# Attention heads of a hybrid decoder layer issued one at a time on TensorE instead of in pairs

**Profile.** One profiled execution on the slowest core, in us unless ns is written; L12 is line 12 of the kernel. 1 busy time (PEld: TensorE's weight loads), 2 busy tenths in 40 slices (PEclk: granted clock), 3 DMA queues, 4 the chain that ended last, 5 costly groups with the idle time before them and its releaser, 6 DMA issues.

```text
span 1393.2 us, 16211 instructions
## 1 busy us (share of the span) xinstructions
PE 1274.1 (91%) x6657; PEld 649.9 (47%) x6657; DVE 455.1 (33%) x832; ACT 351.8 (25%) x588; POOL 48.7 (3%) x74
## 2 busy tenths in 40 slices
PE   5999999999996999999889999989999989899987
PEld 4887799888775333333233333323333323233332
DVE  4767677677765121121111121111121111112111
ACT  4655666455532111111101111101111101011110
POOL 3000001021300000000000000000000000000000
PEclk9999999999997999999999999999999999999999
DMA  8454355344493999999999999999999999999996
GB/s 260 144 181 155 116 182 182 142 134 156 139 370 152 405 421 420 421 421 422 421 422 421 421 421 421 421 421 421 422 421 422 421 421 421 421 421 421 421 421 259
DMA packets 87457, 470.30 MB, mean 338 GB/s; under 512 B 7573, under 2 KB 7649, under 8 KB 38225
## 3 DMA queue, kind: packets, MB, share of 16 engines
q1 hardware_dynamic: 85584, 464.02, 82.6%
q0 software_dynamic: 1792, 5.18, 1.4%
HBM read 468.12 MB, written 1.05 MB: 337 GB/s over the span
## 4 chain that ended last, share of the span: by engine, by line
DMA 49%; PE 42%; DVE 4%; SPq 2%; ACT 2%; issue 1%; DVEq 0%; ACTq 0%
DMA freed<-in_w_gate_up 19%; DMA raw<-in_w_gate_up 15%; PE pu L588 15%; PE pt L958 11%; DMA beyond_rows<-in_w_gate_up 8%; DMA work<-in_w_gate_up 6%; PE pu L626 5%; PE pb L971 4%; SPq L458 2%; PE pt L652 1%; PE pt L809 1%; ACT w_hi L1072 1%; PE pa L821 1%; DVE w_lo L1392 1%; PE pb L903 1%
## 5 line engine op out<-in xcount | busy, mean ns | idle before, releaser
L958 PE MATMUL pt<-freed,xeT 128*64 128x512 f32 x848 | 202.3, 603 | 24.6 <-DMA freed<-in_w_gate_up 24.2
L588 PE MATMUL pu<-w_hi,part_a 128*128 128x512 f32 x512 | 168.2, 401 | 7.3 <-DVE w_lo L1392 5.4
L958 PE MATMUL pt<-raw,xeT 128*64 128x512 f32 x600 | 143.7, 603 | 17.8 <-DMA raw<-in_w_gate_up 17.5
L1392 DVE TENSOR_TENSOR w_lo<-raw,w_hi 128x2048 fp32r<-128x2048 f32 x56 | 128.7, 2317 | 50.3 <-ACT w_hi L1072 50.3
L1800 DVE TENSOR_SCALAR gm<-pt 128x256 f32<-128x256 f32 x64 | 27.2, 425 | 324.3 <-PE pt L958 321.1
L958 PEld LDWEIGHTS pt<-freed,xeT 128*64 128x64 f32 x848 | 52.8, 136 | 145.9 <-issue 73.9
L1818 DVE SCALAR_TENSOR_TENSOR d_parts<-pb,g_row,d_parts 128x512 fp32r<-128x512 f32 x32 | 24.0, 751 | 269.7 <-ACT d_parts L1347 269.7
L588 PEld LDWEIGHTS pu<-w_hi,part_a 128*128 128x128 f32 x512 | 97.8, 191 | 30.2 <-issue 8.0
L1072 ACT ACTIVATE w_hi<-raw 128x2048 fp32r<-128x2048 f32 x56 | 105.8, 1908 | 23.0 <-PE pu L588 20.5
L971 PE MATMUL pb<-freed,actT 128*64 128x512 f32 x448 | 102.9, 598 | 0.1
L588 PE MATMUL pu<-w_lo,part_a 128*128 128x512 f32 x256 | 101.2, 395 | 0.0
(11 more groups left out here) (286 smaller groups left out, 1463.3 us busy)
## 6 DMA issues: line engine op xcount, KB each, us to landing
freed<-in_w_gate_up SPq DMA_DIRECT2D x106, 1024.0 KB, 26.9
raw<-in_w_gate_up SPq DMA_DIRECT2D x75, 1024.0 KB, 26.9
freed<-in_w_down SPq DMA_DIRECT2D x56, 1024.0 KB, 26.9
raw<-in_w_in SPq DMA_DIRECT2D x40, 1024.0 KB, 5.2
beyond_rows<-in_w_gate_up SPq DMA_DIRECT2D x38, 1024.0 KB, 27.0
raw<-in_w_down SPq DMA_DIRECT2D x36, 1024.0 KB, 27.1
work<-in_w_gate_up SPq DMA_DIRECT2D x19, 1024.0 KB, 26.8
gate_s<-in_w_gate_up SPq DMA_DIRECT2D x18, 1024.0 KB, 26.9
```

The lines of the kernel that those rows point to most:

```text
L588: last_mm = pe.matmul(dst, stat_parts[a], move_parts[b], start=first and q == 0, stop=last and q == 2)
L958: mm = pe.matmul(pt[ROWS * b:ROWS * (b + 1), u, :], xe[:, s, :], rows[:, at:at + N], start=False, stop=s == KD - 1, skip_group_check=True)
L1392: dve.tensor_tensor(w_lo[:, g % RING, :, :], raw[:, g % RAW, :, :], w_hi[:, g % RING, :, :], ALU.subtract).then_inc(lo_ready, 1)
```

**Old kernel.**

- median of 3 runs: 1395.03 us (1392.41 to 1395.59)
- profiled execution: its own time: 1395.03 us
- profiled execution: span: 1393.2 us
- TensorE matmul busy: 1274.1 us (91%)
- VectorE busy: 455.1 us (33%)
- ScalarE busy: 351.8 us (25%)
- chain that ended last: DMA 49%, PE 42%, DVE 4%

**Reference program.**

```python
h = rms_norm(x, ln1_w)
proj = h @ w_in                          # (256, 10272)
q, k, v = heads of proj                  # 16 heads of 64
gate_logits = proj[..., COL_DT:].reshape(b, l, 2, 1024)
q, k = rms_norm(q, q_norm_w), rms_norm(k, k_norm_w)
s = q @ k.T * 64 ** -0.5                 # for each head, 256 x 256
s = where(k_pos <= q_pos, s, NEG_INF)
attn = (softmax(s) @ v) @ w_o_attn
ssd = ssd_mixer(...) @ w_o_ssd
gates = sigmoid(gate_logits + gate_b)
x = x + (gates[:, :, 0] * attn + gates[:, :, 1] * ssd) @ w_out
x = x + moe_ffn(rms_norm(x, ln2_w), ...) # 32 experts, top 4
```

**Modification.** The scores, values and turns go head by head. `scores` and `values` take a head, not a pair of heads, with the waits per head. In the loop, step hd issues the scores of head hd, turns the probabilities of head hd-2, multiplies the values of head hd-3, and then runs one gate quarter. Before, step m issued the scores of heads 2m and 2m+1, the values of heads 2m-4 and 2m-3, and then twice a gate quarter followed by the turn of one head of pair m-1. The instructions are the same ones, and the programs of the other engines are untouched.

```diff
--- before.py
+++ after.py
@@ -707,18 +707,16 @@
             product(5)
 
 
-            def scores(m):
-
-                if m == 0:
+            def scores(hd):
+                m, r = divmod(hd, 2)
+                if hd == 0:
                     pe.wait_ge(turn_hi, TURNS[("k", 1)] + 2)
                     pe.wait_ge(decay_ready, 1)
-                else:
-                    pe.wait_ge(scores_read, 2 * m)
-                halves = [(r, slice(HD * r, HD * (r + 1))) for r in range(2)]
-                for r, rows in halves:
-                    pe.matmul(pt[:, r, 0:P], qT[rows, m, 0:P], kT[rows, m, 0:P], start=True, stop=True)
-                for r, rows in halves:
-                    pe.matmul(pt[:, r, P:3 * P], qT[rows, m, P:T], kT[rows, m, :], start=True, stop=True).then_inc(scores_out, 1)
+                if hd >= 2:
+                    pe.wait_ge(scores_read, hd - 1)
+                rows = slice(HD * r, HD * (r + 1))
+                pe.matmul(pt[:, hd % 2, 0:P], qT[rows, m, 0:P], kT[rows, m, 0:P], start=True, stop=True)
+                pe.matmul(pt[:, hd % 2, P:3 * P], qT[rows, m, P:T], kT[rows, m, :], start=True, stop=True).then_inc(scores_out, 1)
 
             def turn_probs(hd):
                 pe.wait_ge(probs_ready, hd + 1)
@@ -729,21 +727,19 @@
                     mm = pe.transpose(pa[:, P * q:P * (q + 1)], pr[:, P * (0, 1, 2)[q]:P * (q + 1)], ident[:, :])
                 mm.then_inc(probs_turned, 1)
 
-            def values(m):
-
-                pe.wait_ge(pt_ready, 2 * m + 2)
-                if m == 0:
+            def values(hd):
+                m, r = divmod(hd, 2)
+                pe.wait_ge(pt_ready, hd + 1)
+                if hd == 0:
                     pe.wait_ge(v_ready, 2)
-                else:
+                if r == 0 and m >= 1:
                     pe.wait_ge(o_lo, m)
-                heads = [(slice(HD * r, HD * (r + 1)), slice(HD * (2 * m + r), HD * (2 * m + r + 1)), w(PT + 3 * P * r, 3 * P))
-                         for r in range(2)]
-                for rows, cols, p_t in heads:
-                    pe.matmul(pb[rows, 0:P], v_sb[:, 0, cols], p_t[:, 0:P], start=True, stop=True)
-                for rows, cols, p_t in heads:
-                    pe.matmul(pb[rows, P:T], v_sb[:, 0, cols], p_t[:, P:2 * P], start=True, stop=False)
-                for rows, cols, p_t in heads:
-                    pe.matmul(pb[rows, P:T], v_sb[:, 1, cols], p_t[:, 2 * P:3 * P], start=False, stop=True).then_inc(pv_out, 1)
+                p_t = w(PT + 3 * P * (hd % 2), 3 * P)
+                rows = slice(HD * r, HD * (r + 1))
+                cols = slice(HD * hd, HD * (hd + 1))
+                pe.matmul(pb[rows, 0:P], v_sb[:, 0, cols], p_t[:, 0:P], start=True, stop=True)
+                pe.matmul(pb[rows, P:T], v_sb[:, 0, cols], p_t[:, P:2 * P], start=True, stop=False)
+                pe.matmul(pb[rows, P:T], v_sb[:, 1, cols], p_t[:, 2 * P:3 * P], start=False, stop=True).then_inc(pv_out, 1)
 
             def gate_product(r, q):
 
@@ -753,16 +749,15 @@
                 g = FIRST_SLAB[n] + q // 2
                 slab_product(g, 2 * (n % 2), hT, 4 * (q // 2), q < 2, q >= 2, [q % 2])
 
-            for m in range(HEADS // 2 + 2):
-                if m < HEADS // 2:
-                    scores(m)
-                if m >= 2:
-                    values(m - 2)
-                for r in range(2):
-                    if m < HEADS // 2:
-                        gate_product(*divmod(2 * m + r, 4))
-                    if 1 <= m <= HEADS // 2:
-                        turn_probs(2 * (m - 1) + r)
+            for hd in range(HEADS + 3):
+                if hd < HEADS:
+                    scores(hd)
+                if 2 <= hd < HEADS + 2:
+                    turn_probs(hd - 2)
+                if hd >= 3:
+                    values(hd - 3)
+                if hd < HEADS:
+                    gate_product(*divmod(hd, 4))
 
 
             def xbc_turns(j):
```

**Effect.** The edit cost 0.77% of the run time.

| | before | after |
|---|---|---|
| median | 1394.82 us (1392.41 to 1395.59, 4 runs) | 1404.93 us (1403.96 to 1406.56, 4 runs) |
| ratio | 1 | 1.0077, 95% interval 1.0059 to 1.0094 |
| profiled execution: span | 1393.2 us | 1404.6 us |

The account below looks back on a forecast made before the run. The prediction took TensorE to bound the kernel where the change acts and behind it up to the experts. About 9 us more for eight pairs, less 3 us in the tail, gave +6 us, 1401.0 us, range 1397.3 to 1404.5.

Parts of the forecast that it names:

- Time added in the stage reaches the end one for one: From the attention stage to the experts: TensorE stays the bound, so time added should reach the end one for one.
- What two heads cost side by side and alone: Scores and values in the attention stage: two heads issued alone cost 0.85 us more than a pair, or 0.95.
- one switch of 0.15 us a head: TensorE in the attention stage: each head switches once more between kinds of operands, an estimated 0.15 us.
- The tail would give back 3 us: End of the attention stage: 1.5 to 2 us of idle time and about 1 us of slow clock go, 3 in all.
- VectorE would keep up: VectorE in the attention stage: same work with a longer period to fit in, so it should keep up.
- The strongest way to the other side: Attention stage: single heads cost no more, the tail with its slow clock goes, -3.5 us, 1391.5 us; chance of faster 0.05.

**Why the prediction was wrong on the size.**

**Time added in the stage reaches the end one for one: right.** The stage grew by 12.96 us and the first product behind it shrank by 1.50, net 11.5; the spans of the two profiled executions differ by 11.4 us, the medians by 10.1.

**What two heads cost side by side and alone: the direction was right, the price too small.** This is the step that failed. The prediction put two heads issued alone at 0.44 us (short scores), 0.89 (long scores) and 1.33 (values), added one switch of 0.15 us a head, and came to 1.1 to 1.25 us a pair, about 9 us in all. Measured were 0.64, 1.06 and 1.60, and 2.00 us a pair in all: 8.17 us before, 10.17 after. With the 2 us of idle time that went from the tail taken out, the stage lost 12.96 + 1.98 = 14.9 us, where about 9 was forecast.

The mistake was in the yardstick. For the lone heads the price was that of a long stream on one tile, 0.111 us for each instruction of 128 columns (16 in 1.78 us). For the pairs it was the distance from start to next start in a short group, which holds the gap at the group's beginning. One head's two short score instructions stream in 0.22 us but take 0.32 from start to next start; the two long ones stream in 0.44 but take 0.53; the six of the values stream in 0.67 but take 0.80. Groups for two heads take the same: 0.32, 0.53 where nothing has to be waited for, and 0.81. So the second head of a pair had been free, gap and all. The long scores of a pair stood in the trace at 0.68 us, and the wait in this number was 0.15 us, not 0.10. Scores and values together went from 1.81 to 3.30 us a pair, 1.49 more where 0.85 was forecast (0.95 with the wait taken off).

The other 0.5 us a pair are whole-array work that now borders on half-tile work more often: the turns took 0.28 more, the gate quarters 0.22. The forecast had 0.3 for this, one extra switch of 0.15 us a head, an estimate with no row behind it. Switches were also undercounted: between row halves, column halves and the whole array TensorE changed three times a pair before and eight times after, five more and not two. The nearest measurement of one change is a step with one fewer, which was 0.12 us shorter (4.97 against 5.09).

**The main cause: one head alone uses half the array, the other half does nothing, and the group takes as long as for two heads.** With 16 groups of each kind in place of 8, this is 1.49 of the 2.00 us more a pair, and so most of the 14.9 us lost in the stage; the tail gave back 3.5, and the layer took 10.1 us longer. Three measurements show it. With a twin for the idle half beside every value matmul of the changed kernel, 96 more instructions in all, the time was 1405.94 us against 1404.93, the stage was 0.5 us longer where work one after the other would have added 10.7, and each twin started together with its partner. With the scores alone put back in pairs it was 1397.87 us, 7 of the 10 us regained. With scores and values in pairs, the values ahead of the turn, and the rest of the new order kept it was 1390.02 us beside 1393.62 for the kernel before, 0.9978 of it (0.9968 to 0.9989). So the order costs nothing; it gains, in each pair by a wait of 0.15 us for ScalarE's copy and in the tail. Each against its own kernel before, the lost pairs are the difference between +10.1 and -3.6, 13.7 us; this holds both the doubled groups and the more frequent changes between half tiles and the whole array.

The Trainium skill's page "TensorEngine Tiling (Array Packing)" states, under "Key Properties", that tiles operate independently and can execute weight loads and matmuls in parallel. The trace agrees: a value matmul and its twin both started at 125.01 us. The same section says that a change of tiling mode drains TensorE. In agreement with it, moving the turn to the other side of the scores, which leaves one change fewer in a step, made the step 4.97 us instead of 5.09. No run here shows that a drain is the reason.

**The tail would give back 3 us: right, 3.5.** The waits of TensorE at the end of the stage, behind the last gate quarter, fell from 3.04 us (0.94, 0.76 and 1.34) to 1.06. The next product ran at a granted clock of 1.00 throughout, where before the first 6.3 us had 0.73, and took 23.22 us instead of 24.72. Together 1.98 + 1.50 = 3.5 us.

**VectorE would keep up: right.** The only wait of TensorE for it that the profile lists in the stage is the 1.06 us in the tail; the steps have none.

**The strongest way to the other side did not happen.** It was that half tiles gain little from standing side by side, so that single heads cost no more, and that the tail gives back 3.5 us. The tail did give back 3.5 us, but the gain of standing side by side is whole: the second head's values add 0.01 us at most (0.81 against 0.80), its scores nothing.

**What to carry to other kernels.**

Where matmuls use only half the rows or columns of the array, count groups and not instructions: in this kernel a group for one head lasts as long as a group for two. Keep the two halves next to each other in the program; strict alternation matters little (without it 1395.89 us against 1394.62, a ratio of 1.0002 with an interval up to 1.0016), but full-array work between them makes both pay. Price a short group by the start-to-next-start distance of a short group, not by the pace inside a long stream, and test a finer order with the pairs intact: here the same order with pairs gained 0.2% instead of losing 0.8%.

**What the runs showed of the hardware that was not expected.**

- Matmuls on different half tiles start out of program order. With the heads of a pair one after the other, the second head's first value matmul started at 119.68 us, ahead of the first head's third one, which stands before it in the program and started at 119.89 at the earliest. The Trainium skill's page "TensorE: Matmul & The Clock Gate" says in its Part 3, under "The mechanism", that matmuls are strictly in program order in start and end; here the measurement differs for the starts, and it decides.
- Going from half tiles to the whole array and back has a price: a turn of three instructions took 0.24 us between two gate quarters and 0.47 between scores and values.
- In the steps read, the weights of the first matmul behind such a change were not loaded ahead. Between two gate quarters the turn's first weight load starts at 137.70 us, 0.23 ahead of its matmul (137.93, kernel before); between scores and values it starts at 133.25, with its matmul at 133.26 (kernel after).
